# Retention heads: outputs alternate between two PSUM banks, and the first head's copies and exchange move into the recurrence program

### Which function is being tuned?

```python
def rotary(t, pos):
    ...
    t1, t2 = t[..., : d // 2], t[..., d // 2:]
    return jnp.concatenate([t1 * cos - t2 * sin, t1 * sin + t2 * cos], axis=-1)

def retention_mix(q, k, v, g, pos, norm_g):
    ...
    def step(R, inp):                      # one chunk of 128 tokens, 8 chunks
        q_, k_, v_ = inp
        att = jnp.einsum('bhtk,bhsk->bhts', q_, k_) * intra
        o = (jnp.einsum('bhts,bhsv->bhtv', att, v_)
             + jnp.einsum('bhtk,bhkv->bhtv', q_, R) * inter[:, :, None])
        R = (chunk_decay[:, None, None] * R
             + jnp.einsum('bhsk,bhsv->bhkv', k_ * to_state[:, :, None], v_))
        return R, o
    ...
```

### Which lines change?

Groups 1 and 3 of a head's outputs go to the bank `keys_ps`, and groups 0 and 2 stay in `outs`. Output g waits for the copy of output g - 2 (within a head), and the first transposes of the next head's keys wait for the copy of its last output instead of ScalarE's copy of the keys. The tiles `raw` and `swapped` and their semaphores now belong to both programs; ScalarE copies the first head's projections to `raw` in the recurrence program, ahead of the last outputs of the recurrence, and the two DMAs of the first exchange are issued there too. The recurrence's own tiles `sig_z` and `sig_minus_z` become the two halves of `raw`.

```diff
@@ hgrn_heads
-        sig_z, sig_minus_z, sig_q = m.sb("sig_z", [P, S]), m.sb("sig_minus_z", [P, S]), m.sb("sig_q", [P, S])
+        raw, swapped, copied, swap_ok = kept["raw"], kept["swapped"], kept["copied"], kept["swap_ok"]
+        sig_z, sig_minus_z, sig_q = raw[:, 0], raw[:, 1], m.sb("sig_q", [P, S])
...
             ring.ask(sp, 2 * HG_HEADS + 2, first_weights(dram, "reten"), kept["asked"]["reten"])
+            exchange_halves(sp, raw, swapped, copied, swap_ok, 0)
...
+            def retention_copy(u):
+                act.wait_ge(projected, 2 * HG_HEADS + u + 1)
+                nc.scalar.copy(raw[:, 1 - u], sums[:, 1 - u].rearrange("p a b -> p (a b)")).then_inc(copied, 1)
...
                 if i + 1 == HG_HEADS:
                     retention_hi(0)
+                    retention_copy(0)
...
                 if i + 1 == HG_HEADS:
+                    retention_copy(1)
                     retention_hi(1)
...
+def exchange_halves(sp, raw, swapped, copied, swap_ok, i):
+    H = P // 2
+    sp.wait_ge(copied, 2 * i + 2)
+    sp.dma_start(swapped[0:H], raw[H:P]).then_inc(swap_ok, 16)
+    sp.dma_start(swapped[H:P], raw[0:H]).then_inc(swap_ok, 16)
@@ retention_heads
+        def outs_of(g):
+            return keys_ps[:].rearrange("p a b -> p (a b)").rearrange("p (u v) -> p u v", u=2) if g % 2 else outs[:]
...
             def head(i):
-                sp.wait_ge(copied, 2 * i + 2)
                 if i:
                     sp.wait_ge(rot_ok, 2 * i)
-                sp.dma_start(swapped[0:H], raw[H:P]).then_inc(swap_ok, 16)
-                sp.dma_start(swapped[H:P], raw[0:H]).then_inc(swap_ok, 16)
+                    exchange_halves(sp, raw, swapped, copied, swap_ok, i)
...
-            for u in range(2):
-                copies(0, u)
             act.wait_ge(consts, 16 * 6)
...
                     nc.scalar.copy(values[:, 2 * g:2 * g + 2, HG_W + i * RET_DV:HG_W + (i + 1) * RET_DV],
-                                   outs[:]).then_inc(out_stored, 1)
+                                   outs_of(g)).then_inc(out_stored, 1)
...
                 if 0 in halves:
-                    pe.wait_ge(copied, 2 * i - 1 + u)
+                    pe.wait_ge(copied, 2 if i == 1 else 2 * i - 1 + u)
...
                     pe.wait_ge(rot_ok, 2 * i + 2)
-                    if half or i:
+                    if half:
                         pe.wait_ge(k_tok_ok, 2 * i + half)
+                    elif i:
+                        pe.wait_ge(out_stored, 4 * i)
...
                 def output(g):
-                    if g or i:
-                        pe.wait_ge(out_stored, 4 * i + g)
+                    if g >= 2 or (i and g == 0):
+                        pe.wait_ge(out_stored, 4 * i + g - 1)
...
                     for c in range(2 * g, 2 * g + 2):
-                        nc.tensor.matmul(outs[:, c % 2, :], scores[:, c, :], v_of(i, c), start=True, stop=False)
-                        mm = nc.tensor.matmul(outs[:, c % 2, :], chunk(q_in[:], c), state[:, c, :],
+                        nc.tensor.matmul(outs_of(g)[:, c % 2, :], scores[:, c, :], v_of(i, c), start=True, stop=False)
+                        mm = nc.tensor.matmul(outs_of(g)[:, c % 2, :], chunk(q_in[:], c), state[:, c, :],
                                               start=False, stop=True)
```

More of the change, by code:

```diff
@@ L549, in gates_z @@
                 act.wait_ge(projected, 2 * i + 1)
-                nc.scalar.activation(sig_z[:], z_of(i), ACT.Sigmoid).then_inc(sig, 1)
-                nc.scalar.activation(sig_minus_z[:], z_of(i), ACT.Sigmoid, scale=-1.0).then_inc(sig, 1)
+                nc.scalar.activation(sig_z, z_of(i), ACT.Sigmoid).then_inc(sig, 1)
+                nc.scalar.activation(sig_minus_z, z_of(i), ACT.Sigmoid, scale=-1.0).then_inc(sig, 1)
                 act.wait_ge(sig, 3 * i + 1)
@@ L554, in gates_z @@
                     act.wait_ge(up, UP * (i - 1) + 2)
-                nc.scalar.activation(f[:], sig_z[:], ACT.Identity, bias=lb[:, 1, i:i + 1],
+                nc.scalar.activation(f[:], sig_z, ACT.Identity, bias=lb[:, 1, i:i + 1],
                                      scale=lb[:, 2, i:i + 1]).then_inc(f_ok, 1)
                 act.wait_ge(sig, 3 * i + 2)
-                nc.scalar.activation(K[:, i % 2], sig_minus_z[:], ACT.Copy, scale=lb[:, 2, i:i + 1]).then_inc(k_ok, 1)
+                nc.scalar.activation(K[:, i % 2], sig_minus_z, ACT.Copy, scale=lb[:, 2, i:i + 1]).then_inc(k_ok, 1)
             def gates_q(i):
@@ L814, in retention_heads @@
         mean, root, rstd = m.sb("mean", [P, TT, HEADS - 1]), m.sb("root", [P, TT, HEADS - 1]), kept["rstd"]
-        raw = m.sb("raw", [P, 2, S])
-        swapped = m.sb("swapped", [P, 2, S])
+        raw, swapped, copied, swap_ok = kept["raw"], kept["swapped"], kept["copied"], kept["swap_ok"]
         rot = m.sb("rot", [P, 2, S])
@@ L832, in retention_heads @@
         consts, zeroed = m.sem("consts"), m.sem("zeroed")
-        projected, copied, swap_ok = m.sem("projected"), m.sem("copied"), m.sem("swap_ok")
+        projected = m.sem("projected")
         parts, rot_ok, q_in_ok = m.sem("parts"), m.sem("rot_ok"), m.sem("q_in_ok")
@@ L845, in retention_heads @@
         SU = NC - 1
-        H = P // 2
         block = m.block()
+        def outs_of(g):
+            return keys_ps[:].rearrange("p a b -> p (a b)").rearrange("p (u v) -> p u v", u=2) if g % 2 else outs[:]
         def parts_of(i):
@@ L886, in copies @@
             def copies(i, u):
[L887 to L890, removed]
+                act.wait_ge(rot_ok, 2 * i)
+                act.wait_ge(swap_ok, 32 * i)
+                act.wait_ge(projected, 2 * i + u - 1)
                 nc.scalar.copy(raw[:, u, :], sums[:, u].rearrange("p a b -> p (a b)")).then_inc(copied, 1)
-            for u in range(2):
-                copies(0, u)
             act.wait_ge(consts, 16 * 6)
@@ L2756, in build @@
             kept["rstd_ok"] = mix.sem("rstd_ok")
+            kept["copied"], kept["swap_ok"] = mix.sem("copied"), mix.sem("swap_ok")
             for stage in ("hgrn", "reten", "gate"):
@@ L2763, in build @@
                     normalised_values(nc, dram, kept)
+                    kept["raw"], kept["swapped"] = heads.sb("raw", [P, 2, S]), heads.sb("swapped", [P, 2, S])
                     hgrn_heads(nc, dram, kept)
```

### Where does the old version spend its time?

How to read it: one execution, slowest core, us unless ns; L and a number is a source line. 1 busy time by engine, 2 the same in 40 slices (tenths; PEclk the granted TensorE clock), 3 DMA queues, 4 the chain that set the end, 5 groups by cost and what they waited for, 6 DMA issues and landing times.

```text
span 1480.3 us, 19089 instructions
## 1 busy us (share of the span) xinstructions
PE 1430.6 (97%) x7882; PEld 1191.5 (80%) x7882; DVE 765.9 (52%) x963; ACT 599.3 (40%) x733; POOL 80.3 (5%) x71
## 2 busy tenths in 40 slices
PE   7999999999999999999999999998799999999998
PEld 6888778877887888788888888987688888777886
DVE  5510366656553444212212225346699999889664
ACT  5410222212233322211111113145488888788565
POOL 0000000000000000000000000001222222221000
PEclk9999999999999999999999999997799999999999
DMA  6200111015220111222222217413899999996341
GB/s 243 86 1 0 50 30 30 15 59 127 57 57 19 40 50 43 61 65 62 64 64 64 64 50 290 145 72 128 322 353 382 393 380 391 373 368 233 115 142 60
DMA packets 103807, 205.26 MB, mean 139 GB/s; under 512 B 12976, under 2 KB 73008, under 8 KB 90160
## 3 DMA queue, kind: packets, MB, share of 16 engines
q1 hardware_dynamic: 93184, 182.89, 35.3%
q0 software_dynamic: 9248, 16.80, 3.1%
q10 hardware_dynamic: 1296, 4.46, 0.7%
HBM read 187.86 MB, written 28.84 MB: 146 GB/s over the span
## 4 chain that ended last, share of the span: by engine, by line
PE 49%; DMA 4%; DVE 2%; ACT 1%; issue 1%; DVEq 0%; ACTq 0%; POOLq 0%
PE two_banks L176 8%; PE two_banks L178 8%; PE two_banks L177 8%; PE two_banks L2539 3%; PE two_banks L2541 3%; PE two_banks L2540 3%; DMA two_chunk_raw<-w_e 3%; PE two_banks L2422 2%; PE two_banks L2424 2%; PE two_banks L2423 2%; PE two_banks L2670 2%; PE two_banks L2671 2%; PE two_banks L2672 2%; PE two_banks L2529 1%; PE two_banks L2458 1%
## 5 line engine op out<-in xcount | busy, mean ns | idle before, releaser
L1331 DVE TENSOR_TENSOR two_chunk_lo<-two_chunk_raw,two_hi 128x2048 fp32r<-128x2048 f32 x96 | 217.4, 2286 | 22.8 <-ACT two_hi L1327 22.8
L1327 ACT CAST two_hi<-two_chunk_raw 128x2048 fp32r<-128x2048 f32 x96 | 180.9, 1914 | 13.2 <-DMA two_chunk_raw<-w_e 12.6
L223 DVE TENSOR_TENSOR mix_w_lo<-mix_w_raw,mix_w_hi 128x1024 fp32r<-128x1024 f32 (+1 forms) x51 | 58.5, 1148 | 194.2 <-ACT mix_w_hi L219 194.2
L176 PE MATMUL front_sums<-mix_hT_hi,mix_w_hi 128*128 128x512 f32 x320 | 128.2, 401 | 2.0 <-ACT reten_raw L891 2.0
L178 PE MATMUL front_sums<-mix_hT_hi,mix_w_lo 128*128 128x512 f32 x320 | 125.2, 391 | 0.0
L177 PE MATMUL front_sums<-mix_hT_lo,mix_w_hi 128*128 128x512 f32 x320 | 125.1, 391 | 0.0
L2539 PE MATMUL two_banks<-two_hi,two_xT_hi 128*128 128x512 f32 x256 | 104.3, 407 | 2.8 <-DVE two_xT_lo L1724 2.3
L219 ACT CAST mix_w_hi<-mix_w_raw 128x1024 fp32r<-128x1024 f32 (+1 forms) x51 | 50.4, 988 | 139.2 <-PE two_banks L178 88.4
L2540 PE MATMUL two_banks<-two_chunk_lo,two_xT_hi 128*128 128x512 f32 x256 | 101.6, 397 | 0.0
L2541 PE MATMUL two_banks<-two_hi,two_xT_lo 128*128 128x512 f32 x256 | 101.5, 397 | 0.0
L176 PE MATMUL two_banks<-mix_hT_hi,mix_w_hi 128*128 128x512 f32 x224 | 87.1, 389 | 0.0
(11 more groups left out here) (318 smaller groups left out, 3024.8 us busy)
## 6 DMA issues: line engine op xcount, KB each, us to landing
two_chunk_raw<-w_e SPq DMA_DIRECT2D x102, 1024.0 KB, 18.6
mix_w_raw<-w_in SPq DMA_DIRECT2D x44, 512.0 KB, 3.9
two_r<-results SPq DMA_DIRECT2D x16, 512.0 KB, 4.9
vals_w_raw<-w_in SPq DMA_DIRECT2D x12, 512.0 KB, 8.1
heads_values<-x SPq DMA_DIRECT2D x8, 512.0 KB, 10.9
reten_swapped<-reten_raw SPq DMA_DIRECT2D x8, 512.0 KB, 6.3
mix_w_raw<-w_b SPq DMA_DIRECT2D x8, 512.0 KB, 4.9
two_x<-x SPq DMA_DIRECT2D x8, 512.0 KB, 6.8
```

The source lines that it names most:

```text
L176: nc.tensor.matmul(out, sh, mh, start=(k == 0), stop=False)
L223: self.nc.vector.tensor_tensor(self.lo[:, u, 0:kt], self.raw[:, u, 0:kt], self.hi[:, u, 0:kt].bitcast(F32), ALU.subtract).then_inc(self.lo ...
L1327: self.nc.scalar.copy(self.high(n)[:], self.raw(n)[:]).then_inc(self.hi_ok, 1)
L1331: self.nc.vector.tensor_tensor(self.low(n)[:], self.raw(n)[:], self.high(n)[:].bitcast(F32), ALU.subtract).then_inc(self.lo_ok, 1)
```

### How long did it take before?

| | |
|---|---|
| time before, median of 3 runs | 1479.05 us (1476.23 to 1480.8) |
| profiled execution: own time, span | 1482.18 us, 1480.3 us |
| TensorE matmul busy | 1430.6 us, 97% of the span |
| VectorE, ScalarE busy | 765.9 us, 599.3 us |
| retention program, from start to last copy | 328.9 to 476.3 us |
| TensorE's waits for ScalarE's copies of the outputs, in all | 3.5 us in 8, longest 0.7 us |
| TensorE's wait for the first head's copy | 2.0 us, once |
| one pass of an output matmul (128x256) | 379 ns median; passes overlap |

### What did the forecast say?

The prediction took TensorE to set the pace, busy nearly all of the retention stage. Output-bank waits (5.0 us) and the seam (0.6 us) summed to 5.6 us, 0.38%, giving 1473.4 us, range 1469.5 to 1478.0.

### What happened to the run time?

The edit hardly moved the run time (-0.46%).

| | before | after |
|---|---|---|
| time, median of 20 runs each | 1480.19 us (1475.69 to 1483.8) | 1472.51 us (1469.72 to 1477.28) |
| ratio, 95% interval | | 0.9954 (0.9944 to 0.9963) |
| profiled span | 1480.3 us | 1474.4 us |
| TensorE matmul busy | 1430.6 us | 1431.1 us |

The kernel is faster by 0.46%, 7.7 us by the medians and 5.5 to 8.3 us by the interval. TensorE's busy time is the same to 0.5 us: waits went, and no work did.

A forecast was written before the change was run, and what follows sets the result against it.

The forecast's parts named there:

- the seam: Between the recurrence and retention programs: with copies done before, TensorE starts retention at about 329.40 instead of 330.03, giving 0.6 us.
- The wait for the copies: Retention outputs: with two banks the third and fourth groups start 0.41 and 0.84 us sooner per head, 5.0 us over four.
- the second group gains nothing: Second group of each retention head's outputs: no gain, as the updates ahead of it end when its copy does.
- The earlier exchange counted as nothing: First head's exchange of halves in retention: it lands earlier, but turning the keys did not wait for it; counted as nothing.
- The feared way to a slower time: Expert stage: the 0.7 granted-clock stretch grows by one 37 us slice, costing about 11 us, leaving 1484.5 us; slower 0.05.

### Why was the prediction right, and which step of it missed?

The kernel became faster because TensorE no longer waits, at the end of each retention head, for ScalarE to copy the previous group of outputs out of the only output bank. With the two banks alone the kernel took 1473.56 us, 0.9959 of before (0.9944 to 0.9974), and the part of the trace from the first head's first state update to the gates shrank from 127.50 to 121.79 us, the same as with the whole change (121.78 us). With both banks in use but the old wait put back, that part took 127.45 us. So the wait is the cause, and not the bank as such.

- **The range and the direction held.** The forecast was 1473.4 us, a gain of 5.6 us or 0.38%; measured were 1472.51 us and a gain of 0.46% (0.37 to 0.56). By the traces the gain is 7.01 us. The 1.4 us more are terms that the forecast left out or counted as nothing: 0.72 us at the outputs, 0.61 us behind the earlier exchange, and 0.08 us at the seam.

- **The wait for the copies: right mechanism, a little too small.** The prediction priced it as the third and the fourth group starting 0.41 and 0.84 us late in each of four heads, 5.0 us. The 0.84 us can be followed in the last head before the change. The last pass of the third group starts at 472.65 (the second pass of TensorE's row at 472.43) and takes 0.38 us, ScalarE's copy of the group runs from 473.07 to 473.65, and the fourth group starts at 473.70. That is 1.05 us from pass to pass instead of 0.21 us. The row of that copy before:

```profile
473.07 0.58 ACT L927 COPY heads_values<-reten_outs 128x512 f32<-128x512 f32 x1 [2.08 <-PE reten_outs L1059]
```

  The Trainium skill's page "TensorE: Matmul & The Clock Gate" says in "Step-by-step: what each phase is for" that back to back the drain of one matmul overlaps the next one's fill, and that an isolated one can't hide it. The trace agrees: passes of 379 ns start 0.215 us apart, and of the 1.05 us the whole 0.38 us of the last pass lie ahead of the copy.

  In all 5.72 us came. The 0.72 us above the estimate fit slow restarts, for which the prediction had no term. Before, the first row of the third and of the fourth group took 0.54 us to the next row instead of 0.43 us, and the second group's first row 0.51 us: 0.30 us a head together. After the change only the third update, in the first three heads, starts 0.05 us late and restarts so: 4 x 0.30 - 3 x 0.16 = 0.72 us. The prediction had said that the second group gains nothing, as the copy ends when the updates ahead of it do. Its weight load had in fact waited 0.22 us for that copy, and its first row now goes on 0.08 us sooner; but in the first three heads the third update, right behind the group, gives back twice that, as its weight load now waits 0.29 us for VectorE's new state. In head 0, before and after:

```profile
360.17 0.30 PEld L1058 LDWEIGHTS reten_outs<-heads_values,reten_scores 128*128 128x128 f32 x2 [0.22 <-ACT heads_values L927]
```

```profile
362.78 0.30 PEld L1064 LDWEIGHTS reten_kv<-heads_values,reten_k_tok 128*128 128x128 f32 x2 [0.29 <-DVE reten_state L977]
```

- **The seam: right.** The first projection was to start about 0.6 us sooner, held then by VectorE's clearing of the state; it started 0.68 us sooner, and the row names that releaser.

- **The earlier exchange counted as nothing: this step was wrong.** The prediction said that turning the keys, which is TensorE's transposing of what VectorE makes from the exchanged halves (the rotation), did not wait for the exchange. Before the change, VectorE ended the rotation just as TensorE came to the keys, and the weight load of the first transpose already waited 0.31 us for it; only the matmul's own row showed no wait. Here are the rows of the timeline before:

```profile
341.76 2.29 DVE L944 TENSOR_TENSOR reten_swapped<-reten_swapped,reten_sin 128x2048 f32<-128x2048 f32 x1 [2.05 <-DMA reten_swapped<-reten_raw]
344.08 2.36 DVE L947 TENSOR_TENSOR reten_rot<-reten_rot,reten_swapped 128x1024 f32<-128x1024 f32 x2
...
346.50 0.42 PEld L1028 LDWEIGHTS reten_keys<-kept_ident,reten_rot 128*128 128x128 f32 x4 [0.31 <-DVE reten_rot L947]
```

  VectorE had waited 2.05 us for the exchange's DMA, and ended the rotation 27.60 us after the recurrence's last head began its state updates. With the seam's 0.68 us alone TensorE would have come to the keys at 26.98 us: by these rows an estimate of 0.6 us of waiting, which is nearly all that the seam gives. So by this estimate the seam's gain was kept only because the exchange came earlier too, which the prediction had not counted on; as the change moved both at once, that term of the sum came out right by luck. With the copies moved but the exchange left behind the loads of constants, one execution shows that wait: TensorE waited 2.20 us for the rotation, and the stretch from the recurrence's last state updates to the gates took 155.67 us against 152.06 us with the whole change. Its size is not the price of the exchange's place: 1.68 us of the wait is data that came later than in the trace before although it was issued at the same point, and 1.28 us of the longer stretch came behind the first transpose, where the granted clock fell to 0.50.

  The earlier exchange gave a further 0.61 us: VectorE, early now, no longer came late to the first scores, whose wait on TensorE fell from 0.77 to 0.18 us. That wait is 0.2 us in all three traces with the exchange moved and 0.8 us in both with copies and exchange left in the retention program. Both moves together, with one output bank, shortened that stretch by 1.30 us; the times (0.9997, 0.9984 to 1.001) can't resolve that.

- **The feared way to a slower time did not come.** In the two profiled executions the slices of the expert stage at a granted clock of 0.7 are the same two before and after.

The sum by the traces, 5.72 + 0.68 + 0.61 = 7.01 us, lies inside the measured interval of 5.5 to 8.3 us.

### What carries over to other kernels?

Where a producer refills the one bank that a consumer is still copying out, price the gap from start to start, not by the idle time in the row: the rows showed 0.17 to 0.24 and 0.68 us of idle time where 0.4 and 0.84 us went, and with the restarts 1.4 us a head. A tile whose use is over at that point (here the keys' bank) gives the second bank; its next use now waits for the last output's copy, and no wait for that shows in the trace after. Before an engine is let go earlier, look at what it will meet next, weight loads too: an input that is ready only just in time is the next wait.

### What did the runs show of the hardware?

- **After the same wait of a little over 2 us TensorE's clock was halved in some executions and not in others.** In the first head's outputs of the recurrence TensorE waits 2.34 us for VectorE's states in all six traces. In three of them (the change, two banks under the old wait, the late exchange) the granted clock then fell to 0.50, that is to 1.2 from 2.4 GHz, for some 3 us; in the other three (before, the banks alone, the moves alone) it stayed at 1.00. At the start of the gates TensorE waits 2.21 us in all six; there the clock fell to 0.50 before, with the change and with the late exchange, and stayed at 1.00 in the other three. What decides it the runs do not show. The row behind the wait in the recurrence, before and after, the same 16 matmuls, in 1.09 and 1.98 us:

```profile
209.82 1.09 PE L771 MATMUL front_sums<-hgrn_state,hgrn_q_scaled 128*64 128x128 f32 x16 [2.34 <-DVE hgrn_state L657]
```

```profile
210.95 1.98 PE L780 MATMUL front_sums<-hgrn_state,hgrn_q_scaled 128*64 128x128 f32 x16 [2.34 <-DVE hgrn_state L666]
```

  The row starts 1.13 us later in the trace after, and at the first state update of the recurrence's last head (the anchor) that trace is 2.11 us late: the lower clock cost about 1 us there. The change edits other lines of the recurrence, but they are not enough to bring the lower clock about: with the moves alone, which share them, the same row starts at 209.83, takes 1.09 us, and the anchor is at 318.86, as before. "What's actually happening" on the Trainium skill's page "TensorE: Matmul & The Clock Gate" describes the clock as a gate with two states. The granted clock in these traces agrees: it lies at 0.50 or at 1.00, apart from the stretches in which it changes.

- **The same exchange, issued 12.8 us after the recurrence's last head began its state updates, let VectorE start 22.9, 23.6 and 24.6 us after that point.** These are the three traces with the exchange behind the loads of constants (before, the banks alone, the late exchange). The spread of 1.7 us is more than the 1.3 us that the change gains up to the first retention head's first state update.
